# Prompt self-attention taken two heads at a time: scores of a pair together, value products interleaved, four buffers

**Trace summary.** The page is one execution under the profiler, slowest core; times in us unless marked ns, Lnnn a source line. Parts: engine busy times, 40 slices in busy tenths (PEclk is TensorE's granted clock), DMA queues, the critical chain, the costliest instruction groups (busy, mean ns, idle before and its releaser), DMA issues.

```text
span 2440.1 us, 36425 instructions
## 1 busy us (share of the span) xinstructions
PE 2302.7 (94%) x14820; PEld 1388.6 (57%) x14820; DVE 1395.7 (57%) x2536; ACT 1043.3 (43%) x1345; POOL 828.7 (34%) x509
## 2 busy tenths in 40 slices
PE   6998768997979799999999999999999999999999
PEld 3445444444647577777777777777644444344444
DVE  5425468374358996648585753010057767776764
ACT  5546524443423234455665656444233323233332
POOL 2422322220212133332323232333255666565400
PEclk9999869999989899999999999999999999999999
DMA  5331357325122033446465656734488887788863
GB/s 183 108 108 52 121 189 258 119 81 201 61 69 70 10 127 129 138 135 212 131 202 161 202 156 204 251 127 136 140 308 321 327 317 290 276 332 330 344 239 132
DMA packets 200551, 445.06 MB, mean 182 GB/s; under 512 B 18417, under 2 KB 83970, under 8 KB 192194
## 3 DMA queue, kind: packets, MB, share of 16 engines
q1 hardware_dynamic: 168562, 326.26, 39.0%
q0 software_dynamic: 31824, 116.48, 12.9%
HBM read 358.40 MB, written 84.02 MB: 181 GB/s over the span
## 4 chain that ended last, share of the span: by engine, by line
PE 70%; DMA 12%; DVE 9%; ACT 5%; issue 3%; SPq 1%; POOL 0%; DVEq 0%; ACTq 0%
PE banks L775 27%; PE banks L815 19%; PE banks L384 13%; DMA arena<-u_t 6%; DMA arena<-g_dram 4%; PE banks L749 2%; PE banks L426 2%; ACT arena L1322 2%; ACT arena L1311 1%; PE banks L796 1%; DMA arena<-mv_c 1%; DVE arena L1830 1%; DVE arena L1812 1%; DVE arena L1709 1%; ACT arena L1108 1%
## 5 line engine op out<-in xcount | busy, mean ns | idle before, releaser
L775 PE MATMUL banks<-arena 128*128 128x320 f16 x6144 | 841.9, 300 | 14.4 <-issue 13.6
L775 PEld LDWEIGHTS banks<-arena 128*128 128x128 f16 x6144 | 599.3, 98 | 247.2 <-issue 15.0
L815 PE MATMUL banks<-arena 128*128 128x512 f16 x3072 | 666.4, 381 | 6.6 <-DVE arena L1819 5.8
L1027 POOL TENSOR_TENSOR arena<-arena 128x1024 f16<-128x1024 f32 x128 | 288.1, 2251 | 670.5 <-ACT arena L1314 670.5
L815 PEld LDWEIGHTS banks<-arena 128*128 128x128 f16 x3072 | 300.7, 98 | 372.2 <-DVE arena L1819 6.8
L384 PE MATMUL banks<-arena 128*128 128x512 f16 x1440 | 314.8, 381 | 1.6 <-issue 1.6
L923 POOL TENSOR_TENSOR arena<-arena 128x2048 f16<-128x2048 f32 x40 | 163.2, 4084 | 402.6 <-ACT arena L1065 402.3
L1812 DVE TENSOR_TENSOR arena<-arena 128x512 f32<-128x512 f32 x128 | 88.0, 688 | 340.4 <-DMA arena<-g_dram 340.2
L1330 ACT ACTIVATE arena<-arena 128x1024 f16<-128x1024 f32 x128 | 134.7, 1052 | 306.9 <-DMA arena<-v_t 216.3
L384 PEld LDWEIGHTS banks<-arena 128*128 128x128 f16 x1440 | 141.0, 98 | 170.8 <-issue 4.7
L1305 ACT ACTIVATE arena<-banks 128x640 f32<-128x640 f32 x128 | 90.1, 704 | 323.1 <-PE banks L775 323.1
(11 more groups left out here) (225 smaller groups left out, 2132.7 us busy)
## 6 DMA issues: line engine op xcount, KB each, us to landing
arena<-u_t SPq DMA_DIRECT2D x128, 512.0 KB, 4.0
arena<-v_t SPq DMA_DIRECT2D x128, 512.0 KB, 9.2
g_dram<-arena SPq DMA_DIRECT2D x128, 320.0 KB, 2.4
w_dram<-arena SPq DMA_DIRECT2D x16, 2048.0 KB, 10.1
arena<-w_dram SPq DMA_DIRECT2D x32, 1024.0 KB, 5.0
arena<-g_dram SPq DMA_DIRECT2D x128, 256.0 KB, 9.0
arena<-w_in SPq DMA_DIRECT2D x12, 1024.0 KB, 5.2
arena<-bias_p POOLq DMA_DIRECT2D x32, 256.0 KB, 3.1
```

Source lines behind the costliest of these rows:

```text
L775: mm = pe.matmul(PS[:, 2 * (n % 2) + i, 0:320], u16[:, n % RING, a, kk, :], b[:, kk, 320 * i:320 * i + 320], start=(kk == 0 and x == 0), s ...
L815: mm = pe.matmul(PS[:, g, :], a16[:, m % YRING, a, t * P:(t + 1) * P], v16[:, m % YRING, b, half * 512:(half + 1) * 512], start=(m == 0 an ...
L1027: pool.tensor_tensor(u16[:, n % RING, 1, :, :].rearrange("p k e -> p (k e)"), ust[:, n % RING, :, :].rearrange("p k e -> p (k e)"), u16[:, ...
```

**Starting point.**

| | before |
|---|---|
| median time of the runs | 2443.99 us |
| the profiled execution: time, span | 2441.93 us, 2440.1 us |
| TensorE matmul busy over the span | 2302.7 us (94%) |
| VectorE, ScalarE, GpSimd busy over the span | 1395.7, 1043.3, 828.7 us |
| self-attention, first scores evicted to last output written | 336.6 to about 448.6 us |
| VectorE's one wait in it for a bias tile | 5.9 us, to 350.54 |
| granted TensorE clock from 337 to 355 us, and from 375 us on | 0.50, 1.00 of full speed |

**Task.**

```python
def chunk_band_attention_prompt(q, k, v, rel_bias):
    ...
    scores = jnp.einsum('bnqhd,bnkhd->bnhqk', qc, k_band).astype(jnp.float32) * (dh ** -0.5) + bias[None, None]
    scores = jnp.where(valid, scores, -1e30)
    p = jax.nn.softmax(scores, axis=-1).astype(v.dtype)
    o = jnp.einsum('bnhqk,bnkhd->bnqhd', p, v_band)
    return o.reshape(b, s, h * dh)
```

**Patch.** Units of two neighbouring heads form a step; a sample unit is a step by itself. TensorE makes both scores of a step one behind the other, on rows 0 to 63 and 64 to 127 of the array, and interleaves the value products of both heads tile by tile, on output columns 0 to 63 and 64 to 127. Its order becomes: scores of step i, values of step i-2, the turn of a sample of step i-3, transposes of step i-1. The buffers for probabilities and their transposes get four places in place of three. The order in which VectorE and ScalarE take the units is unchanged, except that the samples stand at slightly other places.

```diff
-        SMU = spread([("p", h, qt) for qt in range(PT_TILES) for h in range(AH)])
+        SMU_STEPS = [[("p", h, qt), ("p", h + 1, qt)] for qt in range(PT_TILES) for h in range(0, AH, 2)]
+        for b in range(DEC_B):
+            SMU_STEPS.insert(4 + b + (3 * b + 1) // 2, [("s", b, 0)])
+        SMU = [unit for step in SMU_STEPS for unit in step]
...
-            def att_scores(m):
-                kind, a, qt = SMU[m]
+            def att_scores(*units):
+                kind, a, qt = SMU[units[0]]
                 if kind == "p":
                     for t in range(qt + 1):
                         drained(pe, "qT", t)
                         drained(pe, "kT", t)
-                    o, n = 64 * (a % 2), (qt + 1) * P
-                    ps, done = open_group(pe, ("s", m))
-                    pe.matmul(ps[:, 0:n], qT[o:o + 64, a // 2, qt * P:(qt + 1) * P], kT[o:o + 64, a // 2, 0:n],
-                              start=True, stop=True).then_inc(done, 1)
+                    n = (qt + 1) * P
+                    for m in units:
+                        o = 64 * (SMU[m][1] % 2)
+                        ps, done = open_group(pe, ("s", m))
+                        pe.matmul(ps[:, 0:n], qT[o:o + 64, a // 2, qt * P:(qt + 1) * P], kT[o:o + 64, a // 2, 0:n],
+                                  start=True, stop=True).then_inc(done, 1)
                 else:
+                    m, = units
...
-            def att_probs(m):
-                kind, a, qt = SMU[m]
-                pe.wait_ge(sm["att"][2], m + 1)
-                ps, done = open_group(pe, ("PT", m))
-                for k in range(qt + 1 if kind == "p" else 4):
-                    mm = pe.transpose(ps[:, k * P:(k + 1) * P], S_sb[:, m % SM, k * P:(k + 1) * P], ident)
-                mm.then_inc(done, 1)
-                if kind == "s":
-                    ps, done = open_group(pe, ("PT2", m))
-                    pe.transpose(ps[0:DEC_T, 0:P], S_sb[:, m % SM, BANDK:NEWK], ident).then_inc(done, 1)
-
-            def att_values(m):
-                kind, a, qt = SMU[m]
-                drained(pe, "PT", m)
+            def att_probs(*units):
+                for m in units:
+                    kind, a, qt = SMU[m]
+                    pe.wait_ge(sm["att"][2], m + 1)
+                    ps, done = open_group(pe, ("PT", m))
+                    for k in range(qt + 1 if kind == "p" else 4):
+                        mm = pe.transpose(ps[:, k * P:(k + 1) * P], S_at[:, m % SA, k * P:(k + 1) * P], ident)
+                    mm.then_inc(done, 1)
+                    if kind == "s":
+                        ps, done = open_group(pe, ("PT2", m))
+                        pe.transpose(ps[0:DEC_T, 0:P], S_at[:, m % SA, BANDK:NEWK], ident).then_inc(done, 1)
+
+            def att_values(*units):
+                kind, a, qt = SMU[units[0]]
                 if kind == "p":
-                    o = 64 * (a % 2)
-                    ps, done = open_group(pe, ("o", m))
+                    both = []
+                    for m in units:
+                        drained(pe, "PT", m)
+                        both.append(open_group(pe, ("o", m)))
                     for k in range(qt + 1):
-                        mm = pe.matmul(ps[o:o + 64, 0:P], v_tm[:, k, a * 64:(a + 1) * 64], PT_sb[:, m % SM, k, :],
-                                       start=(k == 0), stop=(k == qt))
-                    mm.then_inc(done, 1)
+                        for m, (ps, done) in zip(units, both):
+                            h = SMU[m][1]
+                            o = 64 * (h % 2)
+                            mm = pe.matmul(ps[o:o + 64, 0:P], v_tm[:, k, h * 64:(h + 1) * 64], PT_at[:, m % SA, k, :],
+                                           start=(k == 0), stop=(k == qt))
+                            if k == qt:
+                                mm.then_inc(done, 1)
                 else:
+                    m, = units
+                    drained(pe, "PT", m)
...
-            for m in range(len(SMU) + 3):
-                if m < len(SMU):
-                    att_scores(m)
-                if 2 <= m < len(SMU) + 2:
-                    att_probs(m - 2)
-                if m >= 3:
-                    att_values(m - 3)
-                if m >= 4 and SMU[m - 4][0] == "s":
-                    att_turn(m - 4)
+            steps, m = [], 0
+            for step in SMU_STEPS:
+                steps.append(range(m, m + len(step)))
+                m += len(step)
+            for i in range(len(steps) + 3):
+                if i < len(steps):
+                    att_scores(*steps[i])
+                if 2 <= i < len(steps) + 2:
+                    att_values(*steps[i - 2])
+                if i >= 3 and len(steps[i - 3]) == 1:
+                    att_turn(steps[i - 3][0])
+                if 1 <= i < len(steps) + 1:
+                    att_probs(*steps[i - 1])
...
-                if m >= SM:
-                    full(act, *values_key(SMU[m - SM], "o", m - SM))
-                copy_out(PT_sb[:, m % SM, 0:(qt + 1 if kind == "p" else 4), :], "PT", m)
+                if m >= SA:
+                    full(act, *values_key(SMU[m - SA], "o", m - SA))
+                copy_out(PT_at[:, m % SA, 0:(qt + 1 if kind == "p" else 4), :], "PT", m)
...
-                s = m % SM
-                if m >= SM:
-                    full(dve, "PT" if SMU[m - SM][0] == "p" else "PT2", m - SM)
+                s = m % SA
+                if m >= SA:
+                    full(dve, "PT" if SMU[m - SA][0] == "p" else "PT2", m - SA)
                 ps, free = full(dve, "s", m)
```

More of the change, by code:

```diff
@@ L32 @@
 SM = 3
+SA = 4
 BSLOTS = 4
@@ L165, in peer_stream_step @@
         PT_sb = at(TM + SM * NEWK, SM, 5, P)
+        S_at = at(TA + 2048, SA, NEWK)
+        PT_at = at(TM, SA, 5, P)
         QB = at(BI, 4, DEC_B, 32)
@@ L194, in peer_stream_step @@
         nrm_rs = at(ST + 34, 2, 1)
[L195 to L198, removed]
+        sm_nm = at(ST + 40, SA, 2)
+        sm_sum = at(ST + 48, SA, 2)
+        sm_inv = at(ST + 56, SA, 2)
+        sm_max = at(ST + 64, SA, 2)
         mk_ss = at(ST + 72, 2, 2)
@@ L607, in att_values @@
                             rhs = vc_ring[:, a % 2, k, c] if k < 4 else vn[0:DEC_T, a % 2, c]
-                            mm = pe.matmul(ps[32 * p:32 * p + 32, 0:P], PT_sb[0:rows, m % SM, k, 32 * p:32 * p + 32],
+                            mm = pe.matmul(ps[32 * p:32 * p + 32, 0:P], PT_at[0:rows, m % SA, k, 32 * p:32 * p + 32],
                                            rhs, start=(k == 0), stop=(k == 4), tile_position=(0, 32 * p))
@@ L1223, in softmax_exp @@
                 act.wait_ge(sm["att"][0], m + 1)
-                act.activation(S_sb[:, m % SM, 0:n], S_sb[:, m % SM, 0:n], ACT.Exp, bias=sm_nm[:, m % SM, 0:1],
-                               accum_out=sm_sum[:, m % SM, 0:1]).then_inc(sm["att"][1], 1)
+                act.activation(S_at[:, m % SA, 0:n], S_at[:, m % SA, 0:n], ACT.Exp, bias=sm_nm[:, m % SA, 0:1],
+                               accum_out=sm_sum[:, m % SA, 0:1]).then_inc(sm["att"][1], 1)
             def probs_out(m):
                 kind, a, qt = SMU[m]
-                if m >= SM:
-                    full(act, *values_key(SMU[m - SM], "o", m - SM))
-                copy_out(PT_sb[:, m % SM, 0:(qt + 1 if kind == "p" else 4), :], "PT", m)
+                if m >= SA:
+                    full(act, *values_key(SMU[m - SA], "o", m - SA))
+                copy_out(PT_at[:, m % SA, 0:(qt + 1 if kind == "p" else 4), :], "PT", m)
                 if kind == "s":
-                    copy_out(PT_sb[0:DEC_T, m % SM, 4, :], "PT2", m)
+                    copy_out(PT_at[0:DEC_T, m % SA, 4, :], "PT2", m)
             def values_out(units, name, m, width):
@@ L1580, in att_max @@
                     dve.wait_ge(bias_s_[slot], 16 * (bias_use[m] // BSLOTS + 1))
-                    dve.scalar_tensor_tensor(out=S_sb[:, s, 0:n], in0=ps[:, 0:n], scalar=AD ** -0.5,
+                    dve.scalar_tensor_tensor(out=S_at[:, s, 0:n], in0=ps[:, 0:n], scalar=AD ** -0.5,
                                              in1=bias_ring[:, slot, 512 - n:512], op0=ALU.mult, op1=ALU.add)\
@@ L1586, in att_max @@
                     n = NEWK
-                    dve.scalar_tensor_tensor(out=S_sb[:, s, 0:BANDK], in0=ps, scalar=AD ** -0.5,
+                    dve.scalar_tensor_tensor(out=S_at[:, s, 0:BANDK], in0=ps, scalar=AD ** -0.5,
                                              in1=bs_sb[:, 0:BANDK], op0=ALU.mult, op1=ALU.add).then_inc(free, 1)
                     ps, free = full(dve, "s2", m)
-                    dve.scalar_tensor_tensor(out=S_sb[:, s, BANDK:NEWK], in0=ps[:, 0:DEC_T], scalar=AD ** -0.5,
+                    dve.scalar_tensor_tensor(out=S_at[:, s, BANDK:NEWK], in0=ps[:, 0:DEC_T], scalar=AD ** -0.5,
                                              in1=bs_sb[:, BANDK:NEWK], op0=ALU.mult, op1=ALU.add).then_inc(free, 1)
@@ L1593, in att_max @@
                     drained(dve, "s2", m)
```

(6 more changed lines are left out.)

**Effect.** The edit cost 1.4% of the run time.

The changed kernel takes 2480.47 us, the median of four runs (2480.27 to 2482.0), beside 2445.25 us for the kernel before on the same chip: a ratio of 1.0143, with a 95% interval of 1.013 to 1.0157. It is 35 us slower, where 12.5 us had been forecast.

What follows compares the result with a forecast made beforehand. VectorE was taken to set the pace in the last quarter of prompt self-attention. Stalls of 25 us, less 3.5 us hidden and 9 us of sample-score waits, gave 12.5 us more: 2456.5 us, range 2447 to 2468 us.

Steps and rivals of the forecast that it cites:

- the sum: Self-attention: 25 us of stalls, less 3.5 us hidden and 9 us of sample-score waits gone, gives 12.5 us slower.
- In the last quarter VectorE sets the pace, so TensorE's gain is of little use: Last quarter of prompt self-attention: VectorE, busy 9.15 of 10 us, sets the pace, not TensorE, whose part the change shortens.
- The first head's output waits for exponential, copy and both products: Each pair: chain of 0.73, 0.62 and 1.09 us, 2.4 us in all; VectorE stands still 1.9 to 2.1 us at 512 columns.
- Sixteen stalls of 1.1 to 2 us, about 25 us: VectorE in the attention: 1.9 to 2.1, 1.7, 1.4 and 1.1 us per pair by quarter, four pairs each, about 25 us.
- The waits for sample scores go, 9 us: VectorE in the attention: most of its 11.6 us of sample-score waits go, say 9 us, as TensorE runs ahead.
- 3.5 us of stall hide in the wait for the bias tiles: First pairs of the attention: some 3.5 us of stall is hidden in a bias-tile wait that is there anyway.
- TensorE's projections follow directly: After the attention: TensorE's projections follow directly, so nearly all of the 12.5 us reaches the end, 2456.5 us.
- The strongest way to the other side: First three attention quarters: TensorE sets the pace, halved streaming is gained, stall stays short; some 8 us less, 2436 us; faster 0.10.

Runs made afterwards that it cites:

- Extra distance: Changed kernel, pairs kept, TensorE transposing step i-1 before values of step i-2, VectorE writing outputs of prompt unit m-5 and sample unit m-6: 2489.61 us, ratio 1.0182.
- the filler: Changed kernel plus twelve identity transposes ahead of each pair's value products and second head's transposes in the three later quarters: 2488.3 us, ratio 1.0154.

**Why the prediction was wrong.**

It was right that the kernel gets slower, and where; the size was wrong, 12.5 us forecast and 35 us measured. The step that failed is the sum: it took VectorE's waits for value products at about 25 us, where they came to 39.4 us, and put VectorE's waits for the prompt scores behind each sample at nothing, where they came to 13.6 us.

**The main cause.** TensorE takes the transposes and the value products two heads at a time, while VectorE and ScalarE keep their unit-by-unit order and their distances of one to three units. Each engine works in a fixed order, so each waits in turn for the others. With TensorE's loop alone put back to single units, and all else of the change kept, the kernel took 0.9983 of the time before (1.0143 with the change). With single units and only the scores issued in pairs, it took 0.9978. So neither side-by-side scores nor the four buffers nor the samples' places lose time, but the transposes and value products by steps. Of the 35 us, the interleaved products account for some two fifths: issued head by head within the same steps, the ratio fell to 1.0084. The other three fifths were not divided between the transposes in pairs, the products in steps and the new place of the products ahead of the transposes.

**In the last quarter VectorE sets the pace, so TensorE's gain is of little use: right, but not for the whole attention.** Pairs of products and scores run in the time of one (1.09 and 1.13 us at 512 keys), yet VectorE's idle time in the attention grew by 35.5 us. Earlier in the attention the kernel before left VectorE room (15.9 to 16.8 of 20 us busy from 375 to 435 us). With only the scores issued in pairs it was busy for 18.0 to 18.2 of 20 us there, so TensorE's part had held it back.

**The first head's output waits for exponential, copy and both products: right.** In one pair of the last quarter the copy starts 0.72 us after the exponential, the products 0.83 us after the copy, and they take 1.98 us; VectorE stands still for 2.96 us. With the products issued head by head, the waits for them fell from 39.4 to 13.0 us. The chain was forecast at 0.73, 0.62 and 1.09 us, and the stall at about 2 us.

**Sixteen stalls of 1.1 to 2 us, about 25 us: too small.** The waits for value products came to 39.4 us, 35.4 us more than before. Three things were left out. The end: the last pair's products stand behind 3.8 us of weight splitting on ScalarE, and VectorE waited 9.7 us for them, where 2.1 us had been reckoned. A sample on TensorE: in the second quarter one pair's products stood behind a sample's products (2.52 us) and the next sample's scores (2.02 us), both at half the clock, and VectorE waited 4.1 us where 1.4 us had been reckoned.
**The waits for sample scores go, 9 us: right, but paid back.** They fell from 11.6 to 1.2 us. The forecast left out what takes their place. Behind each sample, VectorE has only one output to write between dividing the second head and taking the next pair's scores, and TensorE makes these only after transposing that second head. Those waits are 13.6 us (1.2 us before) and cancel the gain. This term was missing from the sum altogether.

**3.5 us of stall hide in the wait for the bias tiles: half of it.** That wait fell from 5.9 to 4.0 us.

**TensorE's projections follow directly: right.** They began 32.8 us later, and a stage some 245 us further on 34.4 us later.

Put together: 12.4 us are the missing term of the scores after a sample, 10.4 us the undersized stalls, and 1.6 us the bias wait, against 1.4 us more gained on the sample scores. That gives 12.5 + 12.4 + 10.4 + 1.6 - 1.4 = 35.5 us. This counts VectorE's idle time; it does not say what each term would give back if removed. With VectorE's output of a prompt unit taken one unit later, the waits for value products went from 39.4 to 0.3 us, but 26.7 us of waits for the samples' outputs came in their place, and the ratio fell only to 1.0116.

The strongest way to the other side had been that TensorE sets the pace and its halved streaming is gained, for 8 us less. It was not wholly void: with only the scores in pairs, the attention ended 6.5 us earlier than before. There the part of the change that lets TensorE run ahead is kept without the one that makes it wait. Whether the gain is the shorter streaming or the earlier start of the second score was not separated.

The low clock makes the waits longer, but nothing here shows it as the main cause. VectorE waits for the products at the full clock too, 2.09 us at 512 keys. With useless transposes put into TensorE's idle places, the clock rose to 1.00 in three of the four windows from 375 to 455 us, and the ratio stayed at 1.0154. Eight waits got shorter by 4.2 us together, but the added transposes made four others longer by 11.4 us, so what the clock costs by itself stays open.

**What to carry to other kernels.**

When work is put in groups on one of several engines that run a loop in fixed orders, write down for each engine what its next instruction waits for, including the second member of the group; a shorter engine time is worth little if the first member now waits for the second. Walk through every kind of neighbour (here a single unit between pairs, 13.6 us of waits) and through the last round (9.7 us in one wait). Work that runs ahead, here the scores, could be grouped at no cost (ratio 0.9978); work that closes the ring, here the transposes and value products, could not (1.0143). Extra distance was no way out: results then stood longer in the eight PSUM banks, TensorE waited 15.0 us for them, and the ratio was 1.0182.

**What the runs showed of the hardware.**

Two products on different halves of the array ran in the time of one, for fp32 operands: scores with 64 rows each (four instructions of 512 columns in 1.13 us, where two took 1.12 us) and products with 64 output columns each (sixteen in 1.09 us, where eight took 1.09 us).

The granted clock moved with how much TensorE was given to do. It has two levels, full speed and half of it, and a value between is a mean over a window. In the three windows from 375 to 435 us it was 0.64, 0.74 and 0.80 after the change, with TensorE busy for 15.4, 11.8 and 11.4 us, part of it stretched by the low clock itself. Before it was 1.00 throughout, with 16.8 to 18.4 us busy, and with the filler it was 1.00 in the first two, with 13.9 and 15.8 us busy, and 0.83 in the third, with 16.5. In the changed kernel it was 1.00 from 460 to 461 us and 0.51 from 461 to 462 us, in an idle time of TensorE of 3.05 us that ended at 461.98 us, and it stayed at 0.50 to 470 us, with 3.08 us more of idle time ahead of the products at 468.19 us. The kernel that stalls TensorE also gets slower products, 1.98 for 1.09 us.
